# Rotary exchange on VectorE, centred output weights, an early logarithm table and gate pieces of 512, 384 and 128 columns

**Trace summary.** How to read it: one execution, slowest core, us unless ns; L and a number is a source line. 1 busy time by engine, 2 the same in 40 slices (tenths; PEclk the granted TensorE clock), 3 DMA queues, 4 the chain that set the end, 5 groups by cost and what they waited for, 6 DMA issues and landing times.

```text
span 256.5 us, 5425 instructions; the slowest of 8 cores (254.6 to 256.5 us)
## 1 busy us (share of the span) xinstructions
PE 248.2 (97%) x1874; PEld 233.1 (91%) x1874; DVE 169.7 (66%) x365; ACT 101.7 (40%) x201; POOL 3.5 (1%) x15
## 2 busy tenths in 40 slices
PE   7799999999999999999999999999999999999994
PEld 7679999789999999999989999999999999997783
DVE  0189585788795560665678767787787768867723
ACT  0223220699412111221746346545545464561131
POOL 2000020000000000000000000000000000000000
PEclk9999999999999999999999999999999999999998
DMA  6999999991009708999999999999999999920002
GB/s 159 266 338 336 338 374 326 332 325 38 3 1 256 238 0 215 296 330 331 348 340 346 337 300 326 289 331 337 354 340 341 328 351 331 317 88 0 0 0 84
DMA packets 12074, 64.07 MB, mean 250 GB/s; under 512 B 1552, under 2 KB 3344, under 8 KB 4880
## 3 DMA queue, kind: packets, MB, share of 16 engines
q1 hardware_dynamic: 10512, 61.62, 73.2%
q10 hardware_dynamic: 1536, 2.10, 2.8%
HBM read 62.80 MB, written 0.52 MB: 247 GB/s over the span
## 4 chain that ended last, share of the span: by engine, by line
PE 69%; DMA 13%; DVE 9%; issue 4%; ACT 2%; SPq 1%; DVEq 0%; ACTq 0%
PE bank L694 16%; DMA slot<-w_units 9%; PE bank L369 7%; PE bank L375 5%; PE bank L362 5%; PE bank L364 4%; PE bank L363 4%; DMA slot<-lead 4%; PE bank L613 4%; PE bank L703 2%; PE bank L715 2%; PE bank L704 2%; DVE down_lo L1004 2%; DVE conv_ab L1335 2%; PE bank L769 1%
## 5 line engine op out<-in xcount | busy, mean ns | idle before, releaser
L694 PEld LDWEIGHTS bank<-hT,slot 128*128 128x128 f32 x672 | 78.5, 190 | 1.7
L694 PE MATMUL bank<-hT,slot 128*128 128x130 f32 x672 | 78.8, 275 | 0.0
L1335 DVE SCALAR_TENSOR_TENSOR conv_ab<-bank,conv,conv_ab 128x128 f32<-128x128 f32 x84 | 29.3, 349 | 16.6 <-ACT conv_ab L961 12.2
L1004 DVE TENSOR_TENSOR down_lo<-slot,down_hi 128x1024 fp32r<-128x1024 f32 x22 | 26.7, 1215 | 0.0
L807 ACT ACTIVATE down_hi<-slot 128x1024 fp32r<-128x1024 f32 x22 | 23.0, 1047 | 6.0 <-DMA slot<-w_units 6.0
L961 ACT ACTIVATE conv_ab<-bank,conv 128x128 f32<-128x128 f32 x42 | 19.0, 453 | 11.8 <-PE bank L694 11.8
L807 ACT ACTIVATE part<-slot 128x512 fp32r<-128x512 f32 (+1 forms) x20 | 17.4, 874 | 8.7 <-DMA slot<-lead 8.7
L1004 DVE TENSOR_TENSOR part<-slot,part 128x512 fp32r<-128x512 f32 (+1 forms) x20 | 20.1, 1005 | 0.0
L703 PE MATMUL bank<-down_hi,g_hi 128*128 128x512 f32 x44 | 19.2, 436 | 0.9 <-DVE g_hi L1351 0.9
L973 ACT ACTIVATE conv_ab<-conv_ab 128x128 f32<-128x128 f32 x22 | 6.8, 310 | 33.0 <-DVE conv_ab L1335 33.0
L369 PEld LDWEIGHTS bank<-slot,slot 128*128 128x128 f32 x160 | 18.4, 191 | 0.2
(11 more groups left out here) (225 smaller groups left out, 396.0 us busy)
## 6 DMA issues: line engine op xcount, KB each, us to landing
slot<-w_units SPq DMA_DIRECT2D x48, 1024.0 KB, 12.0
slot<-x_units SPq DMA_DIRECT2D x6, 1024.0 KB, 29.9
slot<-lead SPq DMA_DIRECT2D x4, 256.0 KB, 10.3
gains<-ln SPq DMA_DIRECT2D x1, 1024.0 KB, 10.9
ple_w<-w_units SPq DMA_DIRECT2D x1, 1024.0 KB, 12.7
slot<-xw ACTq DMA_DIRECT2D x3, 256.0 KB, 9.7
slot<-lead ACTq DMA_DIRECT2D x2, 256.0 KB, 10.0
slot<-lead SPq DMA_DIRECT2D x3, 128.0 KB, 3.0
```

Of the source, the lines that this page charges most:

```text
L694: last = mm(dst, w[:, part, k, :], x[:, k, :], start=k == 0, stop=k == NK - 1)
L1004: return V.tensor_tensor(dst, src, hi.bitcast(fp32), ALU.subtract)
L1335: last = V.scalar_tensor_tensor(out=c, in0=u, scalar=par[:, 2 - back:3 - back], in1=c, op0=ALU.mult, op1=ALU.add)
```

**Timings so far.**

| | before |
|---|---|
| median of 3 runs (lowest, highest) | 281.67 us (260.37, 293.58) |
| the profiled execution's own time | 258.16 us |
| its span on the slowest core (all cores 254.6 to 256.5) | 256.5 us |
| TensorE, products / weight loads | 248.2 us (97%) / 233.1 us (91%) |
| VectorE / ScalarE | 169.7 us (66%) / 101.7 us (40%) |
| moved by DMA | 64.07 MB, mean 250 GB/s |
| chain that ended last | TensorE 69%, DMA 13%, VectorE 9%, issue 4%, ScalarE 2% |

**Task.**

```python
rq, rk, rv, rg, aq, ak, av = split(x @ w_in)          # 256,256,512,512,512,128,128 columns
y_ret = retention(rq, rk, rv, rg)                     # per-head RMS norm, times silu(rg)
y_att = sliding_window_attention(rotary(aq, first 16 of 64), rotary(ak), av, sinks)
mix   = concat([y_ret, y_att]) @ w_out                # 1024 x 1024
h     = layer_norm(ALPHA * x + mix, g1, b1)
u     = causal_conv3(h @ w_up) + conv_b               # w_up 1024 x 5632
h     = layer_norm(ALPHA * h + (gelu(a) * b) @ w_down, g2, b2)   # a, b = split(u)
out   = h + sigmoid(h @ w_gate) * (p @ w_ple)         # w_gate 1024 x 1024
```

**Change tried.**

- The attention's rotary exchange is a shuffle of partitions on VectorE in place of a product on TensorE; the permutation matrix is gone.
- The mean over the model's columns is taken out of the output weights: VectorE adds the negative row means to out0 and out1, ScalarE to out2 and out3, and `mean_part` is gone. The mean of the residual alone stays a product.
- out3 gets another slot (7 instead of 3) and is loaded first of the four.
- ScalarE runs a logarithm on one element ahead of the squares.
- The gate's pieces are 512, 384 and 128 columns.

```diff
+EXCHANGE = [(d + HALF_A) % ROPE_DIM if d < ROPE_DIM else d for d in range(32)]
...
-         "x1", "x1_hi", "x2", "x2_hi", "kx", "out0", "out1", "out2", "out3"]
+         "x1", "x1_hi", "x2", "x2_hi", "kx", "out3", "out0", "out1", "out2"]
...
-        "out0": 8, "out1": 11, "out2": 13, "out3": 3}
+        "rk_hi": 11, "xw": 12, "xT2": 13, "x0": 0, "x1": 1, "x2": 2, "x0_hi": 3, "x1_hi": 4, "x2_hi": 5, "kx": 6, "out3": 7,
+        "out0": 8, "out1": 11, "out2": 13}
...
-        PIECES = (slice(0, W), slice(W, W + W // 2), slice(W + W // 2, 2 * W))
+        PIECES = (slice(0, W), slice(W, 2 * W - P), slice(2 * W - P, 2 * W))
...
-            project("rq", bank(4), proj_rq, swap_k)
+            project("rq", bank(4), proj_rq)
             project("aq0", bank(6), proj_aq)
             pe.wait_ge(raw_rk, 2)
-            project("aq1", bank(7), proj_aq, lambda: swap_q(0))
-            pe.wait_ge(rot_ak, 1)
+            project("aq1", bank(7), proj_aq)
+            project("rg0", bank(5), proj_rg)
+            pe.wait_ge(raw_aq, 1)
+            project("rg1", bank(6), proj_rg)
             pe.wait_ge(raw_rq, 1)
-            project("rg0", bank(5), proj_rg, lambda: swap_q(1))
-            project("rg1", bank(6), proj_rg)
...
             pe.wait_ge(a_mix, 1)
-            for j in range(2):
-                wait_unit(pe, f"out{j}")
+            pe.wait_ge(centred_d, 2)
             out_part(0, range(4, NK), True, False)
...
-            wait_unit(pe, "out2")
+            pe.wait_ge(centred_a, 1)
             out_part(1, range(4, 5), True, False)
...
-            wait_unit(pe, "out3")
+            pe.wait_ge(centred_a, 2)
             out_part(2, range(4, NK), True, False)
...
             pe.wait_ge(l_weights, 1)
-            mm(mean_dst, ones_ln[:, :], x_sum[:, :], start=True, stop=False)
-            mean_part(range(4, NK), False)
-            pe.wait_ge(r_mix, 1)
-            mean_part(range(0, 2), False)
-            for n in range(3):
-                out_part(n, range(0, 2), False, False)
-            pe.wait_ge(r_mix, 2)
-            mean_part(range(2, 4), True).then_inc(l_mean, 1)
-            for n in range(3):
-                out_part(n, range(2, 4), False, True).then_inc(o_done, 1)
+            mm(bank(4)[:, 0:QW], ones_ln[:, :], x_sum[:, :], start=True, stop=True).then_inc(l_mean, 1)
+            for p in range(PAIRS):
+                pe.wait_ge(r_mix, p + 1)
+                for n in range(3):
+                    last = out_part(n, range(2 * p, 2 * p + 2), False, p == 1)
+                    if p == 1:
+                        last.then_inc(o_done, 1)
...
             last.then_inc(own_s, 1)
+            act.wait_ge(l_weights, 1)
+            for j in (2, 3):
+                w = unit(f"out{j}", (NK, 256))
+                for k in range(NK):
+                    last = A(w[:, k, :], w[:, k, :], ACT.Identity, bias=w_sum[:, k:k + 1])
+                last.then_inc(centred_a, 1)
+            act.wait_ge(filled, FILLS)
+            A(spare[:, :], ones_rms[:, 0:1], ACT.Ln)
...
+                if swapped is None:
+                    own(V.stream_shuffle(b, raw, EXCHANGE))
+                    swapped = by_sin[:, 0:n * width]
                 own(V.tensor_tensor(a, raw, c, ALU.mult))
+                settle()
                 own(V.tensor_tensor(b, swapped.rearrange("p (n t) -> p n t", n=n), s, ALU.mult))
...
-            for j in range(3):
+            for j in (3, 0, 1, 2):
                 row_sums(j)
             own(V.reduce_sum(x_sum[:, :], xT[:, :, Q0:WIN].rearrange("p k t -> p t k"), AX.X))
+            settle()
+            own(V.reduce_sum(w_sum[:, :], w_sums[:, :, :].rearrange("p j k -> p k j"), AX.X))
+            own(V.tensor_scalar(x_sum[:, :], x_sum[:, :], ALPHA, None, ALU.mult))
+            settle()
+            V.tensor_scalar(w_sum[:, :], w_sum[:, :], -1.0 / MODEL, None, ALU.mult).then_inc(l_weights, 1)
+            dve.wait_ge(l_weights, 1)
+            for j in range(2):
+                w = unit(f"out{j}", (NK, 256))
+                V.tensor_tensor(w, w, w_sum[:, :].unsqueeze(2).to_broadcast([P, NK, 256]), ALU.add)\
+                    .then_inc(centred_d, 1)
...
-            row_sums(3)
-            settle()
-            own(V.reduce_sum(w_sum[:, :], w_sums[:, :, :].rearrange("p j k -> p k j"), AX.X))
-            own(V.tensor_scalar(x_sum[:, :], x_sum[:, :], ALPHA, None, ALU.mult))
-            settle()
-            V.tensor_scalar(w_mean[:, :, :], w_sum[:, :].unsqueeze(2).to_broadcast([P, NK, P]), 1.0 / MODEL, None,
-                            ALU.mult).then_inc(l_weights, 1)
```

More of the change, by code:

```diff
@@ L43 @@
 PI_BELOW = 3.1415925
-A_PERM_A, A_FREQ_R, A_FREQ_A, A_FREQ_PRE = 0, P, P + 1, P + 2
+EXCHANGE = [(d + HALF_A) % ROPE_DIM if d < ROPE_DIM else d for d in range(32)]
+A_FREQ_R, A_FREQ_A, A_FREQ_PRE = 0, 1, 2
 A_END = A_FREQ_PRE + HALF_R
@@ L73 @@
 SLOT = {"akv": 0, "rq": 1, "aq0": 2, "aq1": 3, "rg0": 4, "rg1": 5, "xT0": 6, "xT1": 7, "rk": 8, "rv0": 9, "rv1": 10,
-        "rk_hi": 11, "xw": 12, "xT2": 13, "x0": 0, "x1": 1, "x2": 2, "x0_hi": 3, "x1_hi": 4, "x2_hi": 5, "kx": 6,
-        "out0": 8, "out1": 11, "out2": 13, "out3": 3}
+        "rk_hi": 11, "xw": 12, "xT2": 13, "x0": 0, "x1": 1, "x2": 2, "x0_hi": 3, "x1_hi": 4, "x2_hi": 5, "kx": 6, "out3": 7,
+        "out0": 8, "out1": 11, "out2": 13}
 TURNS = [4, 5, 1, 2, 0, 6, 9, 10, 8, 11]
@@ L171, in build @@
         w_sums, w_sum, x_sum = over("w_sums", rq_rot, [4, NK]), over("w_sum", sin, [NK]), over("x_sum", by_sin, [QW])
-        w_mean = over("w_mean", k_pre, [NK, P])
         kx = slots[SLOT["kx"]][:, :].rearrange("p (k c) -> p k c", k=NK)
@@ L252, in build @@
         raw_rk, raw_ak, raw_rq, raw_aq = (sem("raw_" + n) for n in ("rk", "ak", "rq", "aq"))
-        swap_rk, swap_ak, swap_rq, swap_aq = (sem("swap_" + n) for n in ("rk", "ak", "rq", "aq"))
+        swap_rk, swap_rq = sem("swap_rk"), sem("swap_rq")
         rot_rk, rot_ak, rot_rq, rot_aq = (sem("rot_" + n) for n in ("rk", "ak", "rq", "aq"))
@@ L271, in build @@
                              "d_done", "d_half"))
-        ple_s, ple_done, l_hg, l_h_last, u0_s = (sem(n) for n in ("ple", "ple_done", "l_hg", "l_h_last", "u0"))
+        ple_s, l_hg, l_h_last, u0_s = (sem(n) for n in ("ple", "l_hg", "l_h_last", "u0"))
+        ple_done, centred_d, centred_a = sem("ple_done"), sem("centred_d"), sem("centred_a")
         n_var, n_rstd, n_cg, n_h, n_T, n_hi, n_lo = (
@@ L340, in _ @@
             sp.dma_start(conv[:, :, :], conv_in).then_inc(conv_s, 16)
-            for u in UNITS[UNITS.index("out0"):]:
+            for u in UNITS[UNITS.index("out3"):]:
                 if u == f"up{NF // 2}":
-                    sp.wait_ge(l_mean, 1)
+                    sp.wait_ge(o_done, 3)
                     sp.dma_start(gains[:, :, :], ln2).then_inc(gains_s, 16)
@@ L413, in _, with project @@
             last.then_inc(proj_v, 1)
-            def project(u, dst, done, between=None):
+            def project(u, dst, done):
                 wait_unit(pe, u)
@@ L420, in project @@
                     last = columns(dst[:, n * QW:(n + 1) * QW], lambda k: w[:, k, n * P:(n + 1) * P], queries)
-                    if n == 0 and between is not None:
-                        between()
                 last.then_inc(done, 1)
[L425 to L436, removed]
-            project("rq", bank(4), proj_rq, swap_k)
+            project("rq", bank(4), proj_rq)
             project("aq0", bank(6), proj_aq)
             pe.wait_ge(raw_rk, 2)
-            project("aq1", bank(7), proj_aq, lambda: swap_q(0))
-            pe.wait_ge(rot_ak, 1)
+            project("aq1", bank(7), proj_aq)
+            project("rg0", bank(5), proj_rg)
+            pe.wait_ge(raw_aq, 1)
+            project("rg1", bank(6), proj_rg)
             pe.wait_ge(raw_rq, 1)
-            project("rg0", bank(5), proj_rg, lambda: swap_q(1))
-            project("rg1", bank(6), proj_rg)
             def att_scores():
@@ L640, in _ @@
             out_part(1, range(5, NK), False, False)
-            wait_unit(pe, "out3")
+            pe.wait_ge(centred_a, 2)
             out_part(2, range(4, NK), True, False)
[L647 to L652, removed]
-            pe.wait_ge(l_weights, 1)
-            mm(mean_dst, ones_ln[:, :], x_sum[:, :], start=True, stop=False)
-            mean_part(range(4, NK), False)
-            pe.wait_ge(r_mix, 1)
-            mean_part(range(0, 2), False)
-            for n in range(3):
-                out_part(n, range(0, 2), False, False)
-            pe.wait_ge(r_mix, 2)
-            mean_part(range(2, 4), True).then_inc(l_mean, 1)
-            for n in range(3):
-                out_part(n, range(2, 4), False, True).then_inc(o_done, 1)
+            pe.wait_ge(l_weights, 1)
+            mm(bank(4)[:, 0:QW], ones_ln[:, :], x_sum[:, :], start=True, stop=True).then_inc(l_mean, 1)
[5 more added lines that the diff above has]
+                        last.then_inc(o_done, 1)
             for n in range(3):
@@ L923, in rsqrt @@
```

(9 more changed lines are left out.)

**Estimate beforehand.** TensorE was taken to bound the kernel up to the layer norm, TensorE and the weight stream the feed-forward stage. About 3.0 us gained less 0.3 at the gate leaves 2.7: from 258.2 to 255.5 us, range 251.5 to 260.5.

**Outcome.** The kernel now needs 1.1% less time.

| | before | after |
|---|---|---|
| median of all runs (lowest, highest) | 271.3 us (260.37, 293.58), 4 runs | 258.02 us (257.53, 279.06), 4 runs |
| ratio to the kernel before, undisturbed runs | 1 | 0.9887, 95% interval 0.9843 to 0.9931 |
| the profiled execution's own time | 258.16 us | 257.53 us |
| span of the cores, slowest (median) | 256.5 us (255.7) | 256.0 us (254.2) |

The change makes the kernel 1.1% faster (0.7 to 1.6%), about 2.9 us of the 260.4 and 260.9 us that undisturbed runs of the kernel before took beside it. The medians over all runs contain executions in which some cores ran slower for reasons outside the kernel, and only the ratio is to be read.

A forecast was written before the change was run, and what follows sets the result against it.

The forecast's parts named there:

- TensorE's 3.0 us: Up to the layer norm: without exchanges and mean products TensorE starts the norm about 3.0 us earlier (1.31 + 1.66).
- the gate's new pieces: Gate at the end: 48 narrow products go from 5.5 to 5.4–6.8 us, some 0.4 returns; counted as +0.3 us.
- The exchanges, counted at 1.31 us: Rotary exchanges before the layer norm: three products of 0.43 + 0.44 + 0.44 us leave TensorE's chain.
- The mean products, counted at 1.66 us: Ahead of the layer norm: eight products leave TensorE, 1.42 + 0.46 us less 0.22 kept for the residual's mean.
- only with the early table: Ahead of the normalised heads: removing mean products helps only if ScalarE's 1.28 us table load goes too, else TensorE waits.
- The stream follows: Weight loads: 1.05 MB moves to idle DMA time (3.2 us), the rest is released 1.3 us sooner; over 4 us gained.
- doubly bound: Feed-forward stage: TensorE and weight stream both nearly full, DMA 1.00 busy at 329 GB/s, so nothing there gets shorter.
- The other side: Strongest slower case: late centring eats 3.0 us, 128-column products cost 2.6 us more; about 261 us. Over 2% slower: 0.06.
- Late centring: Weight centring on VectorE and ScalarE ends after its first reader needs it and eats the 3.0 us gain.

**Why the prediction went wrong in its terms, though its ratio came out.**

**The outcome and its cause.** The kernel is 1.1% faster (ratio 0.9887, interval 0.9843 to 0.9931) because TensorE, which works almost without a gap up to the layer norm and bounds the feed-forward stage as well, reaches the first down product 3.3 us earlier on the median core (129.93 us against 133.24). 1.3 us of that come from the three rotary exchanges: with the exchange alone moved to VectorE the kernel before went to a ratio of 0.9946 (0.9901 to 0.9990), and its projections from 19.18 to 17.87 us. 2.36 us come from the output projection and the norm (31.50 to 29.14 us), where the mean products went and the logarithm's table came early. The start was 0.35 us later in this pair of profiles, on other kernels not. Then the narrower last piece of the gate gives 0.88 us back, and the feed-forward stage about 1 us, so that in the two profiled executions the median core's span is 1.5 us shorter (255.7 to 254.2) and the slowest core's 0.5 us (256.5 to 256.0); the timed runs put the gain at 1.8 to 4.1 us.

**The steps that failed.** Two terms of the sum were wrong. First, the prediction let TensorE's 3.0 us pass whole to the end, because the stream of weights would gain over 4 us and so not bind. That gain was worth nothing measurable, and TensorE, 3.3 us early at the first down product, was 2.3 us early at the last one (233.57 us against 235.89). Second, it counted the gate's new pieces at +0.3 us, and they cost 0.88. A third term erred the other way: the mean products with the norm gave 2.36 us and not 1.66. So 1.5 us are left on the median core of the two profiles, where 2.7 were counted.

**The forecast of 255.5 us against 258.02.** The prediction started from the profiled execution's 258.16 us; the undisturbed runs timed beside the changed kernel took 260.4 and 260.9, and later ones beside the experiments 258.3 or more, so the level was taken from one execution that was quicker than its fellows. The forecast ratio, 255.5 to 258.16 or 0.9897, was met by 0.9887. That the ratio agrees is partly luck, since the terms erred in both directions.

**The exchanges, counted at 1.31 us.** Right: 1.3 us off the projections, and no later stage gave it back. The three shuffles on VectorE take 0.45 us each and end ahead of their readers.

**The mean products, counted at 1.66 us and only with the early table.** Undersized: the two together gave 2.36 us. The sum took 0.22 us off 1.42 + 0.46 for the residual's mean, but that product has a row of its own outside the two and stays in both kernels, so 1.88 us of products went. The sum also left out the subtraction of the mean on VectorE, 1.38 us on the old chain behind the last mean product. With the mean taken from the weights it needs no mixed heads any more, and left the chain: the norm's logarithm, which began 2.40 us after the last output product, begins 1.99 us after it. That the removal helps only with the early table was too strong: with the logarithm that loads the table early left out, the changed kernel kept 1.1 us (31.50 to 30.40) and its ratio rose to 0.9939 (0.9918 to 0.9960); the early logarithm alone in the kernel before gave 0.35. 1.1 and 0.35 are 1.45, so 0.9 us exists only where both are done.

**"The stream follows": counted as over 4 us, so that nothing else would bind.** The megabyte moved into idle time was real, and worth nothing that the runs can resolve. Given back to the stream as one more load, it left the ratio at 0.9899 (0.9876 to 0.9922); taken off the stream of the kernel before, at 0.9994 (0.9961 to 1.0026), while the share of busy DMA in the stage fell from 1.00 to 0.95. A share of 1.00 did not mean that the DMA engines set the pace. The queue that issues the loads had itself waited for TensorE to free slots, as the trace of the kernel before shows (what it waited for: us in total, times, longest):

```profile
SPq L319 <- PE bank L694: 75.8, 18, 6.4
```

L694 is the up projection, so in the feed-forward stage TensorE released the stream 18 times after a wait. The prediction read the stage as doubly bound. In all eight kernels at least two cores took 102.5 us for it, on which TensorE has no wait of over 0.1 us but the first, of 0.2 to 0.5 us: TensorE's own work is the bound there.

**That the 3.0 us would reach the end of the feed-forward stage.** About 1 us did not: 102.54 us became 103.67. The changed kernel's cores differ here, from 102.5 us on the earliest two to 104.4, and so do two cores of the kernel before, with up to 103.25. On each of these cores TensorE stands still once more at the end of the stage, for the last block's gated columns (`g_hi`), 0.31 to 1.50 us in the changed kernel and 0.23 and 0.39 before. On core 4 of the changed kernel (start, us, engine, line; the idle time before and what ended it):

```profile
205.80 1.06 ACT L782 ACTIVATE down_hi<-slot 128x1024 fp32r<-128x1024 f32 x1 [4.34 <-DMA slot<-w_units]
...
233.52 0.29 DVE L1337 TENSOR_TENSOR g_hi<-conv_ab 128x128 fp32r<-128x128 f32 x1 [0.24 <-DVE conv_ab L1321]
...
233.96 0.47 PE L678 MATMUL bank<-down_hi,g_hi 128*128 128x512 f32 x1 [1.43 <-DVE g_hi L1337]
```

ScalarE waited 4.34 us for down weights. From 205.9 us to `g_hi` this core's chain no longer runs through TensorE but through ScalarE, VectorE and one more load:

```profile
214.13 10.03 DMA slot<-w_units
```

On core 5, which lost nothing, the chain of the same stretch is TensorE's alone. The waits of ScalarE in this stage, core 5 and then core 4 (us in total, times, longest):

```profile
ACT conv_ab L943 <- PE bank L669: 14.7, 20, 1.4
...
ACT down_hi L782 <- DMA slot<-w_units: 3.6, 3, 1.6
```

```profile
ACT conv_ab L943 <- PE bank L669: 12.4, 16, 1.4
ACT down_hi L782 <- DMA slot<-w_units: 7.8, 4, 4.3
```

So on the slower cores down weights that land late do reach the end, and the time is that of the slowest core. What makes them late is not shown. A megabyte more in the stream did not lengthen the stage (103.19 us), and the changed kernel with the old gate pieces, whose code is the same up to the gate, took 102.85, so 0.8 us lie between two executions of the same code. How much of the 1 us is the change's and how much the profiled execution's stays open.

**The gate, counted at +0.3 us.** The mis-sized term: it is +0.88, 1.42 us of products less 0.54 behind the last one. The 128-column product was put between 0.06 and 0.114 us, and the sum took about the middle (of 5.5 to 6.8 us for the 48 products, where the prediction has 5.4); the trace has 0.11, the upper end, and 384 columns 0.176 in place of 0.171. With the old pieces put back the changed kernel took 255.16 us, ratio 0.9844 (0.9820 to 0.9867), and its gate 11.45 us in place of 12.87. A tighter lower bound was in the trace of the kernel before, though not in the float32r products, of which 256 columns were the narrowest. Eight float32 instructions with only two columns each, and a weight tile of 128 columns each time, took 0.79 us, 0.10 each:

```profile
105.84 0.79 PE bank L628 x8
```

The Trainium skill, page "TensorE: Matmul & The Clock Gate", section "LDWEIGHTS (loading the stationary operand)", gives a weight load as its columns over 1.2 ns, so 107 ns for 128, and the step of 110 ns agrees; the 81 ns that the same page's "Back-to-back issue gap" states for a sustained stream of 128 columns is not met here.

**The other side.** Late centring, the worst case of the prediction, did not happen: VectorE's centring ended at 99.83 us, and its first reader started at 101.9; ScalarE's ended at 104.04, and TensorE needed the first of its two units at about 106.5.

**What to carry to other kernels.**

Two removals that end at the same wait can be worth more together than the sum of each alone (2.36 us here against 1.45), so find which engine arrives last once the first is gone. A DMA share of 1.00 in a stage proves no bound where the loads wait for slots: take a load off and see whether the engines or only the DMA share change. But look at every core: a few late loads set the end on the slower ones, and the slowest core is what is measured. Before cutting the last piece of a product narrower, look for the time of the narrowest product with a weight tile of the same size: here 128 columns of float32r cost as much per product as 256.

**What the runs showed of the hardware that was not expected.**

- A float32r product of 128 columns with a new 128 x 128 weight tile each time takes 0.11 us, like one of 256 columns (0.114); 384 take 0.176.
- In float32 too the columns did not set the step of the narrowest products: two columns with a new weight tile took 0.10 us per instruction, and 130 columns 0.11 (3.58 us for 32).
- The logarithm's table load is 1.28 us, and in the kernel before the logarithm began 0.02 us after it (107.92 + 1.28 = 109.20, then 109.22). The Trainium skill, page "ScalarE: Activation LUTs", section "What ACT_TABLE_LOAD costs", states 1,283 ns, which agrees, and a drain of some 1,380 ns on top, which these rows don't show as a gap behind the load.
- One instruction more or less on ScalarE moved a gap of 0.28 us: without the early logarithm it stood between the norm's logarithm and exponent (0.37 us against 0.09 idle); with it, in the kernel before, an idle time of 0.75 us ahead of the first convolution tap became 0.47. What makes the gap was not tried.
